# Hybrid attention and expert block: positions behind one shared product, merge weights and adaptive blocks earlier, queries and keys projected pair by pair

**Profile.** How to read it: one execution, slowest core, us unless ns; L and a number is a source line. 1 busy time by engine, 2 the same in 40 slices (tenths; PEclk the granted TensorE clock), 3 DMA queues, 4 the chain that set the end, 5 groups by cost and what they waited for, 6 DMA issues and landing times.

```text
span 2514.0 us, 34665 instructions
## 1 busy us (share of the span) xinstructions
PE 2288.3 (91%) x10332; PEld 1717.0 (68%) x10332; DVE 1755.8 (70%) x1942; ACT 1329.7 (53%) x1704; POOL 981.6 (39%) x614
## 2 busy tenths in 40 slices
PE   2899989888899987999659999999999999999997
PEld 2787767544466654455248788887888888888886
DVE  7214656688532331366549999999999999999997
ACT  4214443588510110110137787777777787787775
POOL 1000000277300010112845656656556555555555
PEclk9899999899999998998879999999999999999999
DMA  7021101000233334210537886698887735533344
GB/s 270 17 67 34 42 26 51 13 1 1 84 101 88 101 92 160 88 40 12 201 99 265 276 276 176 186 318 291 256 254 252 226 98 166 179 100 117 102 128 126
DMA packets 138748, 338.18 MB, mean 135 GB/s; under 512 B 30208, under 2 KB 77312, under 8 KB 115904
## 3 DMA queue, kind: packets, MB, share of 16 engines
q1 hardware_dynamic: 99824, 269.82, 29.9%
q0 software_dynamic: 38864, 67.55, 12.0%
HBM read 542.04 MB, written 77.79 MB: 247 GB/s over the span
## 4 chain that ended last, share of the span: by engine, by line
PE 71%; DVE 7%; DMA 6%; issue 6%; ACT 6%; POOL 4%; SPq 0%; DVEq 0%; POOLq 0%; ACTq 0%
PE ps L626 66%; PE ps L828 4%; ACT tmp L903 3%; POOL slot_table L1804 3%; DMA out_rows<-region,tmp 2%; ACT region L903 1%; DMA region<-in_w_ada 1%; DMA gate_up<-in_w_e_up 1%; DVE tmp L1233 1%; PE ps L846 1%; DVE gate_up_parts L1665 1%; DVE gate_parts L1473 1%; DVE rows_low L1659 1%; DMA region<-in_w_out 1%; DMA region<-in_w_e_down 0%
## 5 line engine op out<-in xcount | busy, mean ns | idle before, releaser
L626 PE MATMUL ps<-gate_up_parts,rows_high 128*128 128x512 f32 x2032 | 643.3, 398 | 14.3 <-DVE rows_low L1659 14.3
L1665 DVE TENSOR_TENSOR gate_up_parts<-gate_up,gate_up_parts 128x2048 fp32r<-128x2048 f32 x256 | 580.7, 2309 | 1.3 <-ACT gate_up_parts L1109 1.2
L1109 ACT CAST gate_up_parts<-gate_up 128x2048 fp32r<-128x2048 f32 x256 | 476.4, 1913 | 44.6 <-DMA out_rows<-region 39.0
L626 PE MATMUL ps<-region 128*128 128x512 f32 (+10 forms) x1584 | 443.6, 491 | 55.3 <-DMA region<-in_w_out 13.7
L626 PEld LDWEIGHTS ps<-gate_up_parts,rows_high 128*128 128x128 f32 x2032 | 375.4, 190 | 90.6 <-issue 13.0
L626 PE MATMUL ps<-gate_up_parts,rows_low 128*128 128x512 f32 x1016 | 400.1, 394 | 0.0
L626 PEld LDWEIGHTS ps<-region 128*128 128x128 f32 (+3 forms) x1584 | 188.5, 175 | 282.8 <-issue 220.8
L1828 POOL DMA_INDIRECT out_rows<-region,tmp x127 | 262.8, 2069 | 209.9 <-issue 90.2
L1839 POOL TENSOR_TENSOR down_low<-region,down_high 128x1024 fp32r<-128x1024 f32 x127 | 309.3, 2436 | 8.4 <-issue 3.1
L1817 POOL DMA_INDIRECT region<-h_rows,tmp x128 | 136.7, 1068 | 308.0 <-PE ps L828 262.0
L1124 ACT CAST down_high<-region 128x1024 fp32r<-128x1024 f32 x254 | 253.7, 1049 | 0.8 <-DMA region<-in_w_e_down 0.8
(11 more groups left out here) (260 smaller groups left out, 3566.3 us busy)
## 6 DMA issues: line engine op xcount, KB each, us to landing
gate_up<-in_w_e_gate SPq DMA_DIRECT2D x128, 1024.0 KB
gate_up<-in_w_e_up SPq DMA_DIRECT2D x128, 1024.0 KB
region<-in_w_e_down SPq DMA_DIRECT2D x127, 1024.0 KB
region<-in_w_in SPq DMA_DIRECT2D x36, 512.0 KB, 4.2
region<-in_w_ada SPq DMA_DIRECT2D x64, 256.0 KB, 2.7
region<-in_w_ada SPq DMA_DIRECT2D x4, 2048.0 KB, 16.3
region<-in_x SPq DMA_DIRECT2D x16, 512.0 KB, 15.7
out_rows<-region SPq DMA_DIRECT2D x9, 512.0 KB, 2.6
```

The lines of the kernel that those rows point to most:

```text
L626: return pe.matmul(o, l, r, start=start, stop=stop, skip_group_check=skip)
L1109: act.copy(gu_hi[b][:, :, ks, :], e_gu[b][:, :, ks, :]).then_inc(w_hi, 1)
L1665: dve.tensor_tensor(gu_lo[b][:, :, ks, :], e_gu[b][:, :, ks, :], gu_hi[b][:, :, ks, :].bitcast(F32), ALU.subtract).then_inc(w_lo, 1)
```

**Timings so far.**

| | before |
|---|---|
| measured, median of 3 | 2522.04 us |
| profiled execution, its own time | 2515.95 us |
| its span | 2514.0 us |
| PE busy | 2288.3 us (91%) |
| DVE busy | 1755.8 us (70%) |
| ACT busy | 1329.7 us (53%) |
| POOL busy | 981.6 us (39%) |

**Computes.**

```python
mod = silu(c) @ W_ada + b_ada            # shift1, scale1, gate1, shift2, scale2, gate2
h = rms_norm(x, norm1_g) * (1 + scale1) + shift1
proj = h @ w_in                          # sb_q, sb_k, sb_v, hg_f, hg_i, hg_q, hg_g, g_sb, g_hg
q, k = rms_norm(heads(sb_q, 8)), rms_norm(heads(sb_k, 8))
o_sb = stick_breaking_attention(q, k, heads(sb_v, 8))     # 8 heads of 64
o_hg = hgrn2_chunkwise(...)                                # 4 heads of 128
merged = sigmoid(g_sb) * (o_sb @ w_branch_sb) + sigmoid(g_hg) * (o_hg @ w_branch_hg)
x = x + gate1 * (merged @ w_out)
h2 = rms_norm(x, norm2_g) * (1 + scale2) + shift2
ffn = swiglu(h2, w_s_gate, w_s_up, w_s_down) + routed_experts(h2, ...)   # top 8 of 64 experts
x = x + gate2 * ffn
```

**Modification.**

- `pos`, `cnt` and `eid` stand behind the first shared product instead of the third.
- Queries and keys are projected pair by pair (q0, k0, q1, k1, ...); a score step waits for the keys and queries of its own pair, and the last `qn` stands behind `z` 1.
- The two buffers of merge weights change places; block 0 is loaded once the last `z` has run, and its gate weights are split during the last two `s` steps.
- The order inside merge blocks 0 and 7 is new (gates first in block 0 and in the second half of block 7, branches first elsewhere). Adaptive slices are loaded two ahead, two per job from job 48 on, so that all 64 are summed by job 55; the `a2` jobs move with them.
- The output weights come in four loads with a semaphore each, and the first output product waits for each part where it needs it; it waits for all but the last merged half.

```diff
@@ -147,8 +147,8 @@
         mg_w = [{"gs": part(a, KD, P), "gh": part(b, KD, P), "bs": part(c_, 4, P), "bh": part(d, 4, P)}
-                for a, b, c_, d in ((A_W + 3072, A_W, A_W + 2432, A_W + 1024),
-                                    (A_HG + 4096, A_HG + 5120, A_HG + 6144, A_HG + 6656))]
+                for a, b, c_, d in ((A_HG + 4096, A_HG + 5120, A_HG + 6144, A_HG + 6656),
+                                    (A_W + 3072, A_W, A_W + 2432, A_W + 1024))]
@@ -269,7 +269,8 @@
         g_hi_ready, g_lo_ready = sem("gate_weights_high"), sem("gate_weights_low")
-        merged, wo_in, g2_in = sem("merged"), sem("wo_in"), sem("g2_in")
+        merged, g2_in = sem("merged"), sem("g2_in")
+        wo_in = [sem(f"wo_in{q}") for q in range(4)]
         xr_in = [sem(f"xr_in{t}") for t in range(TT)]
@@ -319,7 +320,7 @@
-        spare = [(kind, cc, half) for kind in ("sq", "sk") for cc in range(PAIRS) for half in range(2)]
+        spare = [(kind, cc, half) for cc in range(PAIRS) for kind in ("sq", "sk") for half in range(2)]
@@ -360,8 +361,6 @@
             proj(*spare.pop(0))
-        job(*pend.pop(0))
-
@@ -375,20 +374,26 @@
                 job("z", m + LAG_S)
+            if m + LAG_S == 1:
+                job(*pend.pop(0))
             if m >= LAG_O and m - LAG_O < NS:
                 job("o", m - LAG_O)
+        merge_order = []
         for dc in range(KD):
-
-
-            order = [(kind, half) for half in range(2) for kind in ("bs", "bh", "gs", "gh")]
-            if dc == KD - 1:
-                order.sort(key=lambda kh: kh[0] in ("bs", "bh"))
-            for i, (kind, half) in enumerate(order):
-                job("mg", kind, dc, half)
-                if i == 3 and dc:
-                    job("a2", dc - 1)
-        job("a2", KD - 1)
+            for half in range(2):
+                branch = [("bs", dc, half), ("bh", dc, half)]
+                gates = [("gs", dc, half), ("gh", dc, half)]
+                gates_first = dc == 0 or dc == KD - 1 and half == 1
+                merge_order += gates + branch if gates_first else branch + gates
+        NM = len(merge_order)
+        ada_done = [min(KD * KD, max(m + 1, 2 * m - 46)) for m in range(NM)]
+        a2_after = {4 * g + 3: b for b, g in enumerate((2, 4, 6, 8, 10, 12, 13, 14))}
+        for m, mj in enumerate(merge_order):
+            job("mg", *mj)
+            if m in a2_after:
+                job("a2", a2_after[m])
         first_merge = {dc: min(n for n, j in enumerate(jobs) if j[0] == "mg" and j[2] == dc) for dc in range(KD)}
+        last_merge = {dc: max(n for n, j in enumerate(jobs) if j[0] == "mg" and j[2] == dc) for dc in range(KD)}
         for t in range(TT + 3):
@@ -401,7 +406,7 @@
             job(*j)
-            if n == 2:
+            if n == 0:
                 job("pos")
@@ -512,13 +517,11 @@
-            def load_ada_slices(b):
-                for k in range(KD):
-                    u = KD * b + k
-                    if u >= 2:
-                        sp.wait_ge(a2_slice, u - 1)
-                    c0 = 2 * D + BANK * b
-                    sp.dma_start(a2_w[u % 2], ada_v[:, k, c0:c0 + BANK]).then_inc(a2_in[u % 2], 16)
+            def load_ada_slice(u):
+                if u >= 2:
+                    sp.wait_ge(a2_slice, u - 1)
+                c0 = 2 * D + BANK * (u // KD)
+                sp.dma_start(a2_w[u % 2], ada_v[:, u % KD, c0:c0 + BANK]).then_inc(a2_in[u % 2], 16)
@@ -532,24 +535,31 @@
             wait_filled(sp, "pj", *chunks[-1], 1)
-            load_merge(0, ("gs", "bs"))
+            load_merge(1, ("gs", "bs"))
+            wait_filled(sp, "z", NS - 1)
+            load_merge(0)
             sp.wait_ge(p_ready, NS)
             wait_filled(sp, "o", NS - 1)
-            load_merge(0, ("gh", "bh"))
-            load_merge(1)
+            load_merge(1, ("gh", "bh"))
             sp.dma_start(part(A_HG + 8192, 4 * D), b_ada[0:1, 2 * D:6 * D].to_broadcast([P, 4 * D])
                          ).then_inc(bada_in, 16)
-            for dc in range(KD):
-                load_ada_slices(dc)
-                if dc + 2 < KD:
-                    wait_filled(sp, "mg", "gh", dc, 1)
+            issued = 0
+            for m in range(NM):
+                while issued < min(KD * KD, ada_done[m] + 2):
+                    load_ada_slice(issued)
+                    issued += 1
+                dc = m // 8
+                if m % 8 == 7 and dc + 2 < KD:
+                    sp.wait_ge(filled, last_merge[dc] + 1)
                     load_merge(dc + 2)
             sp.wait_ge(a2_slice, KD * KD)
             sp.dma_start(g2b, norm2_g[0:1, :].to_broadcast([P, D])).then_inc(g2_in, 16)
             wait_filled(sp, "mg", "gh", KD - 1, 1)
-            sp.dma_start(wo, w_out[0].rearrange("(k p) n -> p k n", p=P)).then_inc(wo_in, 16)
+            for q in range(4):
+                sp.dma_start(wo[:, 2 * q:2 * q + 2, :], w_out[0].rearrange("(k p) n -> p k n", p=P)[:, 2 * q:2 * q + 2, :]
+                             ).then_inc(wo_in[q], 16)
             for t in range(TT):
@@ -718,8 +728,8 @@
                     hp, g, jb, q, c0, diag = steps[j[1]]
-                    if j[1] == 0:
-                        pe.wait_ge(qk_ready, 4 * PAIRS)
+                    if j[1] == 0 or steps[j[1] - 1][0] != hp:
+                        pe.wait_ge(qk_ready, 4 * (hp + 1))
                     for hh in range(2):
@@ -773,10 +783,11 @@
                     _, t, half = j
-                    if t == 0 and half == 0:
-                        pe.wait_ge(wo_in, 16)
-                        pe.wait_ge(merged, 2 * KD)
+                    if t % (TT // 2) == 0 and half == 0:
+                        pe.wait_ge(merged, 2 * KD - (t == 0))
                     for k in range(KD):
+                        if t == 0 and half == 0 and k % 2 == 0:
+                            pe.wait_ge(wo_in[k // 2], 16)
                         last = mm(pb[:, :], mT[:, k, P * t:P * t + P], wo[:, k, BANK * half:BANK * half + BANK],
@@ -952,8 +963,6 @@
                 pb = bank(n)
-                if n == first_merge[0]:
-                    wait_filled(act, "o", NS - 1)
                 if j == ("pt", "i", 0):
@@ -966,11 +975,10 @@
                         chunk_w_high(ci + 2)
-                if kind == "mg" and n == first_merge[j[2]]:
+                if kind == "mg" and j[2] and n == first_merge[j[2]]:
                     dc = j[2]
                     act.wait_ge(mg_in[dc % 2], 64 * (dc // 2 + 1))
-                    if dc:
-                        wait_filled(act, "mg", "gh", dc - 1, 1)
+                    wait_filled(act, "mg", "gh", dc - 1, 1)
                     act.copy(g_hi["gs"], mg_w[dc % 2]["gs"]).then_inc(g_hi_ready, 1)
@@ -1017,13 +1025,14 @@
-                        idx = 2 * (cc + (PAIRS if which == "sk" else 0)) + half
+                        idx = 4 * cc + 2 * (which == "sk") + half
                         if idx >= 2:
                             act.wait_ge(qk_ready, idx - 1)
                         else:
                             act.wait_ge(pad_out, 16)
-                        late = which == "sk" and cc >= 2
-                        wait_emptied(act, where["otr", HEADS_HG - (1 if late else 2), 1])
+                        act.wait_ge(o_sum, 2 * (HEADS_HG if which == "sk" and cc >= 2 else HEADS_HG - 1))
+                        if which == "sk" and cc == 1:
+                            wait_emptied(act, where["otr", HEADS_HG - 2, 1])
                         dst = qT if which == "sq" else kT
@@ -1057,6 +1066,10 @@
                         stick_weights(j[1])
+                    if j[1] >= NS - 2:
+                        g = "gs" if j[1] == NS - 2 else "gh"
+                        act.wait_ge(mg_in[0], 64)
+                        act.copy(g_hi[g], mg_w[0][g]).then_inc(g_hi_ready, 1)
                 elif kind == "o" and j[1] in turn_last:
@@ -1505,7 +1518,8 @@
                     dve.wait_ge(guess, guess_no[n] + 1)
-                    refine(r, pb[:, :], DH * EPS, T2[:, 0:BANK]).then_inc(dve_evac, 1)
+                    late = which == "sk" and cc == PAIRS - 1
+                    refine(r, pb[:, :], DH * EPS, sc_hg if late else T2[:, 0:BANK]).then_inc(dve_evac, 1)
                     wait_emptied(dve, n)
@@ -1570,6 +1584,15 @@
                         keep_and_beta(m + 2)
+                    else:
+                        i = m + 2 - NS
+                        g = ("gs", "gh")[i]
+                        dve.wait_ge(g_hi_ready, i + 1)
+                        ins = V(g_lo[g], mg_w[0][g], g_hi[g].bitcast(F32), ALU.subtract)
+                        if i:
+                            ins.then_inc(g_lo_ready, 1)
+                        else:
+                            step(ins)
                 elif kind == "a2":
@@ -1582,7 +1605,9 @@
                 if kind == "mg":
-                    ada_slice_sum(merge_jobs.index(n))
+                    m = merge_jobs.index(n)
```

(2 more changed lines are left out.)

**Outcome.** Run time went down by 1.6%.

The changed kernel took 2480.76 us (median of 4 runs, 2474.39 to 2484.96), the kernel before 2522.1 us beside it (4 runs, 2518.39 to 2523.42). The ratio is 0.9836, 95% interval 0.9811 to 0.9861: 41.3 us less, inside the range of the prediction. The spans of the two profiled executions, 2514.0 and 2472.5 us, differ by 41.5.

A forecast was written before the change was run, and what follows sets the result against it. TensorE's order of work was taken to set the end, its idle time being what can be won. Terms 3.5 + 4 + 15 + 13.5 + 14 = 50 us, less about 3: 2522 - 47 = 2475 us, range 2462 to 2495.

The forecast's parts named there:

- Positions: Before the expert loop: positions started after the first shared product, not three, shorten the wait for the table; all 14 us arrives.
- The fear that they would slow down beside the shared products: Strongest opposite case: merge loads delay adaptive slices, scatters slow, gains are handed back at the expert stage; 2530 us, slower 0.02.
- First merge block: Merge start: the 5.2 us wait for the last branch weights nearly goes, block 0 being loaded and split during attention; 4 us.
- Merge and output load: Merge to output products: 15 us from gate weight splits, 12 us from earlier output weights, 1.5 us from the clock.
- the splits, 15 us: Merge: seven waits on split gate weights, 16.0 us, end as adaptive slices are loaded two ahead; 15 us.
- The part on the output load: Before the first output product: load starts when the last gate product ends, about 3.5 us of waiting left; 12 us gained.
- The clock's 1.5 us: Output weights stage: 1.5 us gained from a clock that falls less.
- Start of attention: First scores start at once instead of TensorE waiting 7.0 us for last keys; VectorE had no free time; 3.5 us.
- The 3 us taken off for loads that meet each other: Deducted from the 50 us sum of gains: about 3 us for loads that meet each other.
- the total of 47: Whole kernel: the 50 us sum of gains less about 3, taken from 2522 to give 2475 us.

**Why the time fell by 41 us, and where the prediction was right and wrong.**

The main cause of the measured outcome is that two things that TensorE waited for now start earlier, and a third wait was removed from the projections. The positions, put behind the first shared product, bring the expert loop 14 us nearer: with them put back alone the stretch before the loop is 14.2 us longer, and the kernel took 2494.4 us instead of 2480.8. The output weights are loaded from the last gate product on: with one late load, issued behind the last merge product, TensorE waited 12.9 us for it, where the changed kernel waits 0.6, and the kernel took 2492.4 us beside 2485.1 of the changed one. And ScalarE no longer waits for a head's last transposes before it empties query products: that change of waits alone took the kernel before from 2518.5 to 2509.8 us, though about half of what its trace gains there is TensorE's clock. The rest is the first merge block, 2.9 us by the traces; no run takes it back alone.

**Positions, foretold at 14 us: right.** The forecast had them limited by the router's mask, ready at 1149.1 us, and the path from there to the loop on GpSimd unchanged. The stretch from the first output product to the loop fell by 13.7 us, and the scatters took the same 92 us. The fear that they would slow down beside the shared products did not come true.

**First merge block, foretold at 4 us: right at the wait, 2.9 net.** The wait of 5.2 us for the last branch weights became one of 1.2 us for the split. But the split now stands in front of VectorE's last attention step, and the last value product waits 1.1 us longer for it (2.52 instead of 1.39).

**Merge and output load, foretold at 28.5 us with the clock: 15.8 measured up to the first output product and 1 us behind it, and the failed step is the splits, 15 us.** The forecast said that VectorE splits late because it stands at a slice loaded behind the merge weights, and that loading two ahead ends this. The waits stayed at 16.2 us (16.0 before). VectorE's own order is what holds the split, in both kernels: three slices stand behind a multiplication that needs the block's last gate product, and with two buffers the third cannot be loaded before the first is summed. In neither kernel is that slice loaded behind the merge weights; the next ones are issued after it (at 747.5 us before, when it was on its way, and at 736.5 after, when it had been used from 735.4 on). In front of the last block the new two slices per job put six there; the two branch products do cover the split now, as foretold, but the wait is 9.1 us instead of 8.1. Loading ahead can't help when the buffers are full. With the same loads and the split moved in front of the slices the waits vanished and the kernel took 2461.6 us. The part on the output load held: 13.74 and 1.54 us of idle time became 0.57; the forecast had left 3.5. The clock's 1.5 us came as about 1: the first 96 output matmuls took 43.25 us before and 42.2 after, from 970.2 to 1012.4 us, the wait of 0.57 included.

**Start of attention, foretold at 3.5 us: nothing came of it, and this step failed too.** The forecast saw VectorE as the limit, but not the PSUM bank: the last normalization took one that the first score product had just filled, so it waited 6.3 us for that to be read, and the third score product 4.3 us for the normalization. That product starts 14.4 us after the last projection, 12.9 before the change; of these 1.4 us lost 0.3 are left at the end of attention. With the normalization in an idle bank it started after 8.0 us, but only 3.4 us of the 6.4 reached the merge, as VectorE then does the same normalization between its steps on the scores, and the time did not differ from the changed kernel's (2479.6 us).

**Projections, foretold at nothing: 9.2 us by the traces.** The diff's new waits, written as a side line of the pair order, were overlooked: the wait of 9.2 us stood in the trace at 350 us, where the forecast did not look. 4.8 us come from the shorter wait. The other 4.4 go with TensorE's clock, 0.85 and 0.63 in the two stretches of 10 us from 380 to 400 us before and 1.00 after; the first two are means over time at either of its two levels, 1.2 and 2.4 GHz. The Trainium skill, "TensorE: Matmul & The Clock Gate", Part 1, says that the throttled state is the default and activity releases it. A trace of this case agrees: with one late load of the output weights the granted clock was 0.76 in the 10 us behind 12.9 us without work, with TensorE busy for 9.93 of them, and 1.00 from 1000 us on. Why the fall shows in some executions of the same instructions and not in others no run here tells.

**The 3 us taken off for loads that meet each other: not seen.** The expert loop took 1234.0 us before and 1233.9 after; a second trace of the changed kernel has 1241.3, so a loss of 3 us there could not be told from the scatter.

So the total of 47 came near the measured 41 partly by luck: 15 us of splits and the 3.5 at attention did not come, and 9.2 us in the projections, 4.4 of them from the clock, had not been foreseen.

**What to carry to other kernels.**

When a buffer's wait names an engine's last step, ask which read of the buffer is really last: an earlier signal of another engine may do; here it was worth 8.6 us by the medians. Before loading further ahead, look at what the consumer's in-order queue holds in front of the urgent operation, and at how many buffers it has; moving the urgent operation ahead of the patient ones took 16 us of waits away here, where loading ahead took none. When a job is put between others, check which PSUM bank it gets, as a ring gives it one that its neighbour has just filled.

**What the runs showed of the hardware that was not expected.**

- The granted clock can fall in one execution and not in another of the same instructions: from 380 to 400 us it was 1.00 in two traces of the changed kernel, and 0.56 and 0.76 in one of a variant that does not differ from it up to there (the positions put back), whose last projections started 6.6 us later (406.55 against 399.92).
- The expert loop, the same in all kernels, took from 1233.9 us (the changed kernel) to 1243.7 us (the waits alone: span 2514.6, loop from 1270.91) in the profiled executions. Of the 8.4 us between the spans of the two traces of the changed kernel (2472.5 and 2480.9) the loop makes 7.4, so for a change in front of the loop the landmarks of a trace tell more than medians of four runs.
- Where VectorE splits the gate weights before it sums the slices, the split fell together with GpSimd's sum of the two branches and took 3.52 us for its two operations, against 2.48 behind the slices. The Trainium skill, "SBUF — State Buffer", "Who interferes with whom", says that a VectorE operation with two inputs in SBUF and a GpSimd operation that reads SBUF exclude each other, one waiting for the other's end. The numbers agree in direction: the additional 1.04 us is no longer than GpSimd's operation (1.27 us in that run).
